# Waits of the first two stages of a fused decoder layer reordered: pooled evictions, loads, pooled tiles

## The chip, the cores and the metric

The kernel runs on one core of a Trainium2 chip. The metric is the device time of one execution in microseconds (us), as the median of several runs. A profile of one execution was taken by the hardware profiler; its times are those of that execution. Engines are named as in the profile: PE is TensorE (PEld its weight loads), DVE is VectorE, ACT is ScalarE, POOL is GpSimd, SP is SyncE, which here only issues transfers.

## What is computed

One layer of a decoder for a prompt of 2048 tokens and a group of 64 sample tokens (8 sequences of 8), in float32: an adaptive normalisation, an input projection whose 1024 columns feed two mixers side by side (a causal multi-scale pooling mixer and an S5 state-space mixer), an output projection with a gated residual, a second normalisation, and a hierarchical mixture of experts. Cut to what the change touches:

```
mod = silu(c) @ w_ada + b_ada;  sh1, sc1, g1, sh2, sc2, g2 = split(mod, 6)
u   = modulate(rmsnorm(x, n1), sh1, sc1) @ w_in
pool_out = ((trailing means of u[:, :512] over 2/4/8/16 tokens) - u[:, :512]) @ pool_w * pool_scale
ssm: h_t = a * h_{t-1} + B u_t (complex diagonal, 32 groups of 64 states); y = Re(C h) + D u
ssm_out = gelu(y) * sigmoid(gelu(y) @ glu_w + glu_b)
x  = x + g1 * (concat(pool_out, ssm_out) @ w_out)
h2 = modulate(rmsnorm(x, n2), sh2, sc2)
x  = x + g2 * moe(h2);  y = rmsnorm(x, final_norm_g)
```

## The kernel before, in words

Every engine has its program written out by hand, and engines wait for each other by semaphores. A float32 product is made of three matmuls (lines 126, 127, 128): each operand is split into a high and a low part, the high one by a copy on ACT, the low one by a subtraction on DVE.

**First stage ("front", 0 to 346 us).** Four blocks `b` of 512 tokens, eight steps `m` in each. In a step PE makes one product of 24 matmuls (`product`, bank psM, two of them), then eight small matmuls of the second ada projection (`ada_second`, line 550, weights `raw2` in two buffers). In the steps of `POOL_AT` it also multiplies a pooled tile into the single bank psC (`pooled_product`, line 631), which waits until ACT has scaled the pooled tile before it into `pst` (`pooled_out`, line 774; its transfer to `mix_d` in line 776). In others it fills small tables: kk (line 619, `KK_AT`), vb (line 609). POOL makes the pooled tiles; DVE makes tables by rotations (lines 859 to 867). ACT evacuates each product (`evac`, lines 746 and 752) and in the last block also issues half of the state-input stores (line 758). SP's program loops over the same steps: stores of the state input `ust` (443), loads of the state input `U` (`last_load` 409, `fetch` 427), the early part of table `VB` (429), the ada weights (353), stores of tables (374, 380, 384), and, with the last step, the output weights `wp_raw` (`out_weights`, 415), whose high half ACT copies (837). At the end PE multiplies state inputs by tables (line 713, 16 pairs) and DVE copies the results to `H` (1044). A barrier ends the stage.

**Second stage ("middle", 346 to 694 us).** DVE makes the low halves of the output weights (`out_lo`, 1898) and of the tiles that come from the pooling mixer (`m_split`, 1796), a table `rho` (1902), and eight half scans (`scan`, lines 1806 to 1825), two for each `y`. PE follows the list `SEQ`: `p1 t` is the pooled half of tile t's output projection (`pool_half`), `pool q` a pooled product of sample tokens, `y q` the state-space output (`outputs`, 1452 and 1456), then the gate products (`glu`). ACT follows the same list: it copies the high half of tile t (`m_split`, 1625), two `p1` ahead. Then a loop over 16 tiles of 128 tokens and one of samples follows: SP loads a tile of x and its partial sums (`tile_load`, 1308 and 1312) and stores the result (`store`, 1318 and 1320); DVE adds the residual (`residual`, 1861 to 1865), normalises (1876, 1881), and makes the low half of the gate's input (`g_split`, 1835); PE makes the rest of the projection, the gate and a transpose. Router weights and rows for the sample tile are loaded by SP ahead of that loop (1381 to 1391), behind a wait for two memsets (`r_zero`), then the state output of the third block (`g_load(2)`, 1300).

**Third stage (694 to 1196 us).** Routing and experts, which the change does not touch.

The buffers that set the order around the change are few: one bank psC with one staging tile `pst`; two buffers for ada weights; two slots each for `mraw`, `xt` and `part`. SP issues its transfers in program order, so each waits for those ahead of it.

```
POOL_AT = {2: 0, 3: 1, 4: 2, 6: 3}
def pooled_product(b, q): ... pe.wait_ge(s["p_evac"], n)
SEQ = [("p1", 0), ("p1", 1), ("pool", 0), ("p1", 2), ("pool", 1), ("pool", 2), ("pool", 3), ("y", 0), ("p1", 3), ...
```

## Time and profile before

| what | value |
|---|---|
| device time, three runs | 1196.57, 1196.64, 1199.83 us; median 1196.64 |
| profiled execution | 1198.03 us, its span 1196.2 us |
| busy, share of the span | PE 1090.0 us (91%), DVE 770.9 (64%), ACT 506.9 (42%), POOL 270.9 (23%) |
| PE's granted clock, mean | 0.966 of full speed |
| HBM | 169.36 MB read, 75.84 MB written |

The span is the stretch from the first to the last instruction; 1.83 us of the profiled execution lie outside it. A clock of 1.00 is 2.4 GHz, 0.50 is 1.2 GHz. In a timeline the bracket behind an instruction gives the idle time before it and what ended it; "issue" means that nothing the profile shows ended it. "SPq" and "ACTq" rows are transfers that an engine issues: start, and how long the issue took. "xN" counts the instructions that a row gathers. A matmul's row gives its time from start to end; since matmuls are pipelined, the distance of the starts (0.23 us for 128x512 at full clock) is what counts.

### The profile page before, as it was taken

To read this page: it belongs to the slowest core of one execution; us is meant where nothing else is said; L and a number is where in the kernel's file an instruction comes from. 1 tells how busy PE (TensorE), PEld (TensorE's weight loads), DVE (VectorE), ACT (ScalarE), POOL (GpSimd) and SP (SyncE) were. 2 spreads that over 40 slices of the span, in tenths; PEclk is the share of its full clock that TensorE was granted. 3 is DMA by queue.
4 is the path that set the end of the run, shared out by engine and by line. 5 is a ranking of instruction groups with operands and counts; after the bars stand their busy time and mean duration, and the time that the engine had idled before them with its cause. 6 is when DMAs were issued, how large, how long until landed. Compare 5 with 4: busy or idle time off the path is not lost. (4 is left out here: it accounts for less than half of the span.)

```text
span 1196.2 us, 18291 instructions
## 1 busy us (share of the span) xinstructions
PE 1090.0 (91%) x5541; PEld 807.9 (68%) x5542; DVE 770.9 (64%) x1276; ACT 506.9 (42%) x715; POOL 270.9 (23%) x331
## 2 busy tenths in 40 slices
PE   4799999997978989998999988999999999999991
PEld 2356767675645767776888646877777777788750
DVE  5555565647589993367887778555676555555375
ACT  5233232321113334445665334555565444445372
POOL 0046261716014000000000002333333322223312
PEclk9799999999888999998999999999999999999996
DMA  9824645547477539565766565897789777775597
GB/s 286 298 104 115 188 131 166 155 143 250 116 205 169 175 118 258 190 163 214 246 223 218 194 229 204 249 290 216 213 256 284 212 213 221 215 205 110 105 377 296
DMA packets 173109, 245.71 MB, mean 205 GB/s; under 512 B 70720, under 2 KB 128784, under 8 KB 170183
## 3 DMA queue, kind: packets, MB, share of 16 engines
q1 hardware_dynamic: 147273, 178.22, 46.6%
q0 software_dynamic: 13536, 48.66, 16.6%
q10 hardware_dynamic: 12246, 18.14, 4.5%
q8 instruction: 30, 0.49, 0.2%
q14 instruction: 24, 0.20, 0.0%
HBM read 169.36 MB, written 75.84 MB: 205 GB/s over the span
## 5 line engine op out<-in xcount | busy, mean ns | idle before, releaser
L126 PE MATMUL experts_psGU<-weights_we_hi,experts_x_hi 128*128 (+1 forms) x344 | 143.0, 416 | 2.5 <-issue 1.3
L128 PE MATMUL experts_psGU<-weights_we_lo,experts_x_hi 128*128 (+1 forms) x344 | 136.0, 395 | 0.0
L127 PE MATMUL experts_psGU<-weights_we_hi,experts_x_lo 128*128 (+1 forms) x344 | 135.8, 395 | 0.0
L126 PE MATMUL front_psM<-front_hT_hi,front_w_hi 128*128 128x512 f32 x256 | 108.2, 423 | 0.9 <-DVE front_hT_lo L998 0.9
L127 PE MATMUL front_psM<-front_hT_hi,front_w_lo 128*128 128x512 f32 x256 | 102.1, 399 | 0.0
L128 PE MATMUL front_psM<-front_hT_lo,front_w_hi 128*128 128x512 f32 x256 | 101.8, 398 | 0.0
L2485 POOL DMA_INDIRECT acc_d<-experts_o_sb,experts_to_col x40 | 67.9, 1696 | 129.9 <-issue 69.9
L126 PEld LDWEIGHTS experts_psGU<-weights_we_hi,experts_x_hi 128*128 128x128 f32 x344 | 64.6, 188 | 28.1 <-issue 15.0
L2656 DVE TENSOR_TENSOR experts_x_lo<-experts_psX,experts_x_hi 128x1024 fp32r<-128x1024 f32 x42 | 51.4, 1225 | 37.5 <-ACT experts_x_hi L2549 37.5
L2646 DVE TENSOR_TENSOR weights_we_lo<-weights_we_raw,weights_we_hi (+1 forms) x64 | 75.5, 1220 | 0.0
L128 PEld LDWEIGHTS experts_psGU<-weights_we_lo,experts_x_hi 128*128 128x128 f32 x344 | 64.5, 188 | 15.5
L127 PEld LDWEIGHTS experts_psGU<-weights_we_hi,experts_x_lo 128*128 128x128 f32 x344 | 64.8, 188 | 11.8
L2104 POOL MEMSET routing_prio<- 128x1 f32 x4 | 0.3, 98 | 320.3 <-POOLq L117 320.0
L126 PE MATMUL experts_psD<-weights_wd_hi,experts_hT_hi 128*128 x172 | 71.8, 418 | 0.1
L2662 DVE SCALAR_TENSOR_TENSOR experts_hid<-experts_sg_e,all_gate,experts_psGU 128x256 f32<-128x256 f32 x43 | 20.7, 480 | 74.9 <-ACT experts_sg_e L2555 74.9
L127 PE MATMUL experts_psD<-weights_wd_hi,experts_hT_lo 128*128 x172 | 68.1, 396 | 0.0
L2675 DVE TENSOR_TENSOR experts_o_sb<-experts_psD,experts_g2r 128x1024 f32<-128x1024 f32 x43 | 52.6, 1224 | 23.7 <-PE experts_psD L128 23.7
L128 PE MATMUL experts_psD<-weights_wd_lo,experts_hT_hi 128*128 x172 | 67.8, 394 | 0.0
L126 PE MATMUL middle_psO<-front_wp_hi,middle_mp_hi 128*128 128x512 f32 (+1 forms) x136 | 55.1, 405 | 6.1 <-DVE middle_mp_lo L1796 6.0
L126 PEld LDWEIGHTS front_psM<-front_hT_hi,front_w_hi 128*128 128x128 f32 x256 | 49.0, 191 | 16.4 <-issue 3.6
L2555 ACT ACTIVATE experts_sg_e<-experts_psGU 128x256 f32<-128x256 f32 x43 | 16.5, 384 | 102.1 <-PE experts_psGU L128 102.1
L126 PE MATMUL middle_psO<-middle_ws_hi,middle_m_hi 128*128 128x512 f32 (+1 forms) x136 | 55.9, 411 | 1.3 <-DVE middle_m_lo L1852 1.3
(514 smaller groups left out, 2559.5 us busy)
## 6 DMA issues: line engine op xcount, KB each, us to landing
front_raw<-in_w_ada SPq DMA_DIRECT2D x32, 512.0 KB, 4.0
weights_we_raw<-in_exp_w_gate SPq DMA_DIRECT2D x16, 1024.0 KB
weights_we_raw<-in_exp_w_up SPq DMA_DIRECT2D x16, 1024.0 KB
weights_wd_raw<-in_exp_w_down SPq DMA_DIRECT2D x16, 1024.0 KB, 13.2
front_xraw<-in_x_prompt SPq DMA_DIRECT2D x4, 2048.0 KB, 9.5
front_raw<-in_w_ada SPq DMA_DIRECT2D x8, 1024.0 KB, 14.8
part_d<-middle_ev ACTq DMA_DIRECT2D x16, 512.0 KB, 4.2
middle_xt<-in_x_prompt SPq DMA_DIRECT2D x16, 512.0 KB, 4.2
```

What stands on the lines that cost most here:

```text
L126: pe.matmul(out, l_hi, r_hi, start=start, stop=False)
L127: pe.matmul(out, l_lo, r_hi, start=False, stop=False)
L128: return pe.matmul(out, l_hi, r_lo, start=False, stop=stop)
L2104: pool.memset(prio[:, j:j + 1], float(4 - j)).then_inc(con, 1)
L2485: pool.indirect_dma_start(acc_d, bass.IndirectOffsetOnAxis(tc[:, u, :], 0), osb[:, u, :], None, compute_op=ALU.add).then_inc(added, 16)
L2555: act.activation(sg[:], psG[:, u, 0:FH], ACT.Silu).then_inc(sg_ok, 1)
L2646: dve.tensor_tensor(w_lo[:, u, q, :], wraw[:, u, q, :], w_hi[:, u, q, :].bitcast(F32), ALU.subtract).then_inc(wlo, 1)
L2656: dve.tensor_tensor(x_lo[:, u], psX[:].rearrange("p (k n) -> p k n", k=KD), x_hi[:, u].bitcast(F32), ALU.subtract).then_inc(xlo, 1)
L2662: dve.scalar_tensor_tensor(out=hid[:, u, :], in0=sg[:], scalar=R.gate[:, bass.ds(t, 1)], in1=psG[:, u, FH:2 * FH], op0=ALU.mult, op1=ALU.m ...
L2675: dve.tensor_tensor(osb[:, u, :] if to is None else to, psD[:], g2r[:, u, :], ALU.mult).then_inc(oev, 1)
```

## The change

It has six parts.

1. ACT's `pooled_out` of a pooled tile stands ahead of the next product's `evac`, no longer behind it.
2. In the last block, SP issues the last piece of the state input ahead of the output weights, and the early load of `VB` in step 4, no longer in step 0 behind the load of `U`.
3. `mraw` has a fixed place, and its first two loads are issued at the end of the first stage's program, no longer at the start of the second.
4. DVE makes the first two splits, and all four `out_lo`, before it fills `rho`.
5. `p1 3` goes ahead of `pool 3` and `y 0`. The split of tile 3 stands inside the second half scan on DVE; ACT makes the split of tile 4 behind `pool 3`.
6. SP's router and sample-row loads, with their wait, stand behind the first `store` and `tile_load(2)`.

```diff
@@ -268,6 +269,8 @@
         wp_in, wp_h = T.wp_in, T.wp_h = [k.sem("fr_" + n) for n in ("wp_in", "wp_h")]
+        T.m_in = [k.sem(f"m_in{i}") for i in range(2)]
+        mraw = T.mraw = k.at("mraw", [P, 2, QH, P], MRAW_AT)
         raw1_in = [k.sem(f"fr_raw1_in{i}") for i in range(4)]
@@ -425,6 +428,8 @@
                     sp.dma_start(U[:, :, 0:c1], u_d[:, :, 0:c1]).then_inc(s["u_last"], 16)
+
+                def fetch_vb():
                     sp.wait_ge(tst_out[1], 16 * VB_KEEP)
@@ -442,10 +447,10 @@
                                              ust[:, m % 2, i * CB:(i + 1) * CB]).then_inc(ust_out[m % 2], 16)
+                            if b + 1 == NBLK:
+                                last_load(m)
                             if b + 1 == NBLK and m + 1 == KD:
                                 out_weights()
-                            if b + 1 == NBLK:
-                                last_load(m)
                         if 8 * b + m + 2 < 8 * NBLK:
@@ -454,6 +459,8 @@
                             fetch()
+                        if m == 4 and b + 1 == NBLK:
+                            fetch_vb()
                         if m == 0 and b >= 1:
@@ -479,6 +486,9 @@
                 sp.wait_ge(s["p_out"], 16 * QH * NBLK)
+                for t in range(2):
+                    sp.dma_start(mraw[:, t], mix_d[0:HALF, t * P:(t + 1) * P].rearrange("(q p) n -> p q n", p=P)
+                                 ).then_inc(T.m_in[t], 16)
                 sp.wait_ge(s["cl_out"], 16 * NCK)
@@ -808,6 +818,8 @@
                     for m in range(KD):
+                        if m - 1 in POOL_AT:
+                            pooled_out(b, POOL_AT[m - 1])
                         evac(b, m)
@@ -823,8 +835,6 @@
                             table(vb_fill(2 * b + VB_AT[m - 1]), BLK, 1)
-                        if m - 1 in POOL_AT:
-                            pooled_out(b, POOL_AT[m - 1])
                         if m - 1 in KK_AT:
@@ -1130,11 +1140,12 @@
 P1_END = 5
-SEQ = [("p1", 0), ("p1", 1), ("pool", 0), ("p1", 2), ("pool", 1), ("pool", 2), ("pool", 3), ("y", 0), ("p1", 3),
+SEQ = [("p1", 0), ("p1", 1), ("pool", 0), ("p1", 2), ("pool", 1), ("pool", 2), ("p1", 3), ("pool", 3), ("y", 0),
        ("p1", 4), ("y", 1), ("p1", 5), ("p1", 6), ("y", 2), ("p1", 7), ("p1", 8), ("y", 3), ("fin", 0), ("p1", 9),
...
 GLUS = QH * (NBLK + 1)
+SPLITS = {2: [], 3: [], 4: [5, 6]}
 LEAD = QH + 1
@@ -1194,7 +1205,9 @@
         yst.append(k.over("yst2", [P, 2, NCH], "nprow"))
-        mraw = k.sb(st, "mraw", [P, 2, QH, P])
+        mraw = T_.mraw
+        assert k.top == MRAW_AT
+        k.hold(st, "mraw", MRAW_AT, 2 * QH * P * 4)
         mp_hi = k.sb(st, "mp_hi", [P, 2, QH, P], F32R)
@@ -1319,8 +1333,6 @@
 
-                for t in range(2):
-                    m_load(t)
                 sp.dma_start(sprow[:], a["state_pool"][0].rearrange("b j c -> (b j) c")).then_inc(s["smp_in"], 16)
@@ -1377,24 +1389,25 @@
                         sp.dma_start(n2[:], a["norm2_g"].broadcast_to([P, D])).then_inc(s["rows_in"], 16)
-                sp.wait_ge(s["r_zero"], 2)
-                sp.dma_start(rw[:, :, 0:4], a["router_w1"][0].rearrange("(k p) n -> p k n", p=P)).then_inc(s["rw_in"], 16)
...
-                for dst, c0 in ((g1, 2 * D), (a2, 4 * D), (sh2, 3 * D)):
-                    sp.dma_start(dst[0:TS, 1, :], mod_d[1:ROWS, c0:c0 + D].unsqueeze(1)
-                                 .broadcast_to([NSEQ, LSEQ, D])).then_inc(s["rw_in"], 16)
                 g_load(2)
...
                         tile_load(t + 2)
+                    if t == 0:
+                        sp.wait_ge(s["r_zero"], 2)
+                        sp.dma_start(rw[:, :, 0:4], a["router_w1"][0].rearrange("(k p) n -> p k n", p=P)).then_inc(s["rw_in"], 16)
...
+                        for dst, c0 in ((g1, 2 * D), (a2, 4 * D), (sh2, 3 * D)):
+                            sp.dma_start(dst[0:TS, 1, :], mod_d[1:ROWS, c0:c0 + D].unsqueeze(1)
+                                         .broadcast_to([NSEQ, LSEQ, D])).then_inc(s["rw_in"], 16)
                     if t in (3, 7):
@@ -1731,8 +1744,8 @@
                         pool_half(n)
-                        if n + 2 < NT:
-                            m_split(n + 2)
+                        for t in SPLITS.get(n, [n + 2] if n + 2 < NT else []):
+                            m_split(t)
                         if n == 9:
@@ -1743,6 +1756,8 @@
                         pooled_out(n)
+                        if n == QH - 1:
+                            m_split(4)
                     elif what == "y":
@@ -1796,7 +1811,7 @@
 
-                def scan(q, half):
+                def scan(q, half, between=None):
                     ks = slice(q * QP, (q + 1) * QP)
@@ -1810,6 +1825,8 @@
                     ch.link(tt(vt[:, 1, :, 1:], t[2], t[3], ALU.subtract))
+                    if between is not None:
+                        m_split(between)
                     for i in range(2):
@@ -1899,16 +1916,16 @@
                 out_lo(1)
-                dve.tensor_copy(rho[:, :, 1:], sm[:, 6, :].unsqueeze(2).broadcast_to([P, PAIRS, HC]))
-                ch.link(dve.memset(rho[:, :, 0:1], 0.0))
                 m_split(0)
...
                 m_split(1)
+                dve.tensor_copy(rho[:, :, 1:], sm[:, 6, :].unsqueeze(2).broadcast_to([P, PAIRS, HC]))
+                ch.link(dve.memset(rho[:, :, 0:1], 0.0))
                 late = 2
...
                     for half in range(2):
-                        scan(q, half)
+                        scan(q, half, 3 if q == 0 and half == 1 else None)
                         if half == 1:
@@ -1916,7 +1933,9 @@
                             dve.sem_inc(s["h_ready"], 1)
-                        if late < 9:
+                        if q == 0 and half == 1:
+                            late += 1
+                        elif late < 9:
                             m_split(late)
```

How instructions move, in program order. ACT in the first stage, steps 2 to 5 of the first block; `zu` and `ust` are evacuated products, `pst` the scaled pooled tile. Before:

```order
L746 COPY front_zu<-front_psM 128x512
L774 ACTIVATE front_pst<-front_psC,front_pscale 128x512
L776 DMA mix_d<-front_pst 128x512
L738 ACTIVATE front_hf<-front_psT,front_B_111,front_A_110 128x512 x2
L752 COPY front_ust<-front_psM 128x64x8
L774 ACTIVATE front_pst<-front_psC,front_pscale 128x512
```

and after:

```order
L784 ACTIVATE front_pst<-front_psC,front_pscale 128x512
L786 DMA mix_d<-front_pst 128x512
L756 COPY front_zu<-front_psM 128x512
L748 ACTIVATE front_hf<-front_psT,front_B_111,front_A_110 128x512 x2
L784 ACTIVATE front_pst<-front_psC,front_pscale 128x512
L786 DMA mix_d<-front_pst 128x512
L762 COPY front_ust<-front_psM 128x64x8
```

The scaling and its transfer stand one evacuation earlier in each of the four steps.

SP at the end of the first stage, from the last step's stores on; `u_d` and `mix_d` are buffers in HBM. Before:

```order
L443 DMA u_d<-front_ust 8x16x64 x4
L415 DMA front_wp_raw<-in_w_out 128x4x512 x2
L409 DMA front_U<-u_d 128x8x64
L384 DMA cl_d<-front_CLst 256x1x288
L477 DMA u_pool<-front_tail 128x4x15
```

and after:

```order
L448 DMA u_d<-front_ust 8x16x64 x4
L412 DMA front_U<-u_d 128x8x64
L418 DMA front_wp_raw<-in_w_out 128x4x512 x2
L387 DMA cl_d<-front_CLst 256x1x288
L484 DMA u_pool<-front_tail 128x4x15
L370 DMA mod_d<-front_modA 9x256 x4
L383 DMA kk_d<-front_tst 16x128 x4
L490 DMA front_mraw<-mix_d 128x4x128 x2
```

The last piece of the state input has changed places with the output weights, and the two loads of `mraw` are the last transfers of the stage.

SP at the start of the tile loop; `rw` are router weights, `gf` the state output, the three rows `64x1x1024` the sample rows, `acc_d` and `h_d` the stored tile. Before:

```order
L1391 DMA middle_g_3841<-mod_d 64x1x1024
L1391 DMA middle_a_3842<-mod_d 64x1x1024
L1391 DMA middle_sh_3843<-mod_d 64x1x1024
L1300 DMA middle_gf<-g_d 128x8x64 x4
L1318 DMA acc_d<-middle_xt 128x1024
L1320 DMA h_d<-middle_h_3844 128x1024
L1308 DMA middle_xt<-in_x_prompt 128x1024
L1312 DMA middle_part<-part_d 128x1024
```

and after:

```order
L1314 DMA middle_gf<-g_d 128x8x64 x4
L1332 DMA acc_d<-middle_xt 128x1024
L1334 DMA h_d<-middle_h_3846 128x1024
L1322 DMA middle_xt<-in_x_prompt 128x1024
L1326 DMA middle_part<-part_d 128x1024
L1399 DMA middle_rw<-in_router_w 128x8x4
L1401 DMA middle_rw<-in_router_w 128x8x4 x4
```

The state output, the first store and tile 2's loads now stand ahead of all sixteen router and sample-row loads.

## Rows read from the trace of the kernel before

**Rows 1.** Waits of PE over the whole run; columns: us in all, times, longest.

```profile
PE front_psC L631 <- ACT front_pst L774: 10.8, 7, 5.0
PE middle_psX L126 <- DVE middle_g_lo L1835: 6.4, 2, 5.1
...
PE front_psT L713 <- DMA front_U<-u_d: 2.8, 1, 2.8
```

**Rows 2.** Timeline of PE, block 1; start us, us, instruction, count [idle before it <-releaser].

```profile
152.25 0.64 PE L550 MATMUL front_psA<-front_raw,front_cT 128*32 128x256 f32 x8
...
159.46 0.64 PE L550 MATMUL front_psA<-front_raw,front_cT 128*32 128x256 f32 x8
...
171.18 0.63 PE L619 MATMUL front_psX<-front_CLst,front_Bb 64*16 64x128 f32 x16
```

**Rows 3.** Busy time by stretch, engines, PE's granted clock, DMA share, GB/s.

```profile
347.00:400.00 53.00, 43.01 (x189) 32.63 (x190) 51.37 (x73) 14.88 (x27) 17.85 (x20) 0.87 0.71 179
422.00:443.70 21.70, 20.16 (x97) 14.38 (x97) 21.24 (x33) 6.41 (x13) 0.00 (x0) 1.00 0.40 123
...
553.00:559.00 6.00, 5.88 (x14) 4.71 (x15) 5.63 (x7) 3.29 (x5) 0.00 (x0) 0.50 0.37 124
```

**Rows 4.** Timeline of ACT, block 3 and the output weights.

```profile
299.91 0.69 ACT L774 ACTIVATE front_pst<-front_psC,front_pscale 128x512 f32<-128x512 f32 x1 [3.66 <-issue]
...
338.81 3.89 ACT L837 CAST front_wp_hi<-front_wp_raw 128x1024 fp32r<-128x1024 f32 x4 [8.80 <-DMA front_wp_raw<-in_w_out]
```

**Rows 5.** Timeline of PE, block 3.

```profile
286.35 1.08 PE L550 MATMUL front_psA<-front_raw,front_cT 128*32 128x256 f32 x8 [2.69 <-DMA front_raw<-in_w_ada]
287.36 2.07 PE L631 MATMUL front_psC<-front_pooled,front_pw 128*128 128x512 f32 x2
...
295.10 0.64 PE L550 MATMUL front_psA<-front_raw,front_cT 128*32 128x256 f32 x8
...
310.82 0.64 PE L550 MATMUL front_psA<-front_raw,front_cT 128*32 128x256 f32 x8
```

**Rows 6.** Timeline of SP's queue in block 3.

```profile
268.64 6.96 SPq L429 DMA_DIRECT2D front_VB<-vb_d  x1
...
277.33 0.36 SPq L353 DMA_DIRECT2D front_raw<-in_w_ada  x1
...
329.72 1.08 SPq L415 DMA_DIRECT2D front_wp_raw<-in_w_out  x2
332.20 0.37 SPq L409 DMA_DIRECT2D front_U<-u_d  x1
```

**Rows 7.** Timeline of DVE, last rotation, first instruction of the second stage, one split.

```profile
309.76 0.42 DVE L867 TENSOR_TENSOR front_E<-front_t 128x256 f32<-128x256 f32 x1
...
346.68 2.36 DVE L1898 TENSOR_TENSOR middle_wp_lo<-front_wp_raw,front_wp_hi 128x1024 fp32r<-128x1024 f32 x2 [0.54 <-PEq L300]
...
400.28 0.69 DVE L1796 TENSOR_TENSOR middle_mp_lo<-middle_mraw,middle_mp_hi 128x512 fp32r<-128x512 f32 x1 [1.09 <-ACT middle_mp_hi L1625]
```

**Rows 8.** Timeline of SP's queue at the start of the tile loop.

```profile
519.27 0.38 SPq L1381 DMA_DIRECT2D middle_rw<-in_router_w  x1
...
527.53 6.96 SPq L1300 DMA_DIRECT2D middle_gf<-g_d  x4
534.53 0.82 SPq L1318 DMA_DIRECT2D acc_d<-middle_xt  x1
...
540.30 0.37 SPq L1312 DMA_DIRECT2D middle_part<-part_d  x1
```

**Rows 9.** Timeline of DVE in the tile loop.

```profile
525.15 1.22 DVE L1865 TENSOR_TENSOR middle_xt<-middle_xt,middle_tmp 128x1024 f32<-128x1024 f32 x1
...
546.11 1.23 DVE L1861 TENSOR_TENSOR middle_tmp<-middle_psO,middle_part 128x1024 f32<-128x1024 f32 x1 [3.92 <-issue]
...
557.81 1.23 DVE L1861 TENSOR_TENSOR middle_tmp<-middle_psO,middle_part 128x1024 f32<-128x1024 f32 x1
```

**Rows 10.** Timeline of PE in the tile loop.

```profile
553.12 0.77 PE L126 MATMUL middle_psX<-middle_g_hi,middle_gw_hi 128*128 128x512 f32 x1 [5.07 <-DVE middle_g_lo L1835]
```

22 lines of the change are left out of this document (12 added, 10 removed).

## The prediction

> **What bounds the kernel now.** I read the waits of PE first, then each of its long waits in the timeline of the engine that ends it. PE is busy nearly throughout, so a microsecond is won where PE stands still or runs at its lower clock, and only if no other engine sets the end of that stretch. PE waits 10.8 us in seven places for the scaled copy of the single pooled bank, 6.4 us for the low half of the gate's input, 2.8 us for the last piece of the state input [rows 1]. In the first stage PE sets the pace: a step of block 1 is 7.21 us long from one ada product to the next (159.46 − 152.25) [rows 2], and PE works through nearly all of it. In the second stage, up to the last output product of the scans, DVE sets it: 51.37 of 53 us busy from 347 to 400, and 21.24 of 21.7 from 422 to 443.7 [rows 3]. Then comes a loop over tiles of 128 tokens in which DVE and PE are close to each other. Routing and experts get the same work later or earlier, nothing else; I carry the shift through.
>
> **Blocks 0 to 2, ACT's order.** ACT scaled a pooled tile only after the evacuation of the next product, so the bank psC came free one product late. Six of the seven waits, 10.8 − 5.0 = 5.8 us, belong to these three blocks (two each) [rows 1]. With the scale put ahead, ACT needs the pooled product alone, which ends a whole product before the next pooled product is due: 7.21 us against 0.69 us of scaling [rows 2, 4]. ACT's evacuation of the product moves back by the scale, 0.69 us [rows 4]; its bank is one of two, so PE does not see it. **−5.8 us**; bounds −4 (a third of the waits turn out to be for the pooled tile itself, which GpSimd makes) and −5.8.
>
> **Block 3, three effects.** (a) The load of the early state-input table VB takes SP 6.96 us to issue, and the weights for the next ada product stand behind it: issued at 277.33, PE goes on at 286.35, 9.0 us later, after 2.69 us of waiting [rows 5, 6]. With VB out of the way they leave up to 6.96 us sooner, and 2.69 are missing: −2.69. (b) After that wait PE runs slowly: the pooled product's two matmuls take 2.07 us. That step is 295.10 − 286.35 = 8.75 us against 7.21: −1.54 [rows 2, 5]. (c) In the last block ACT also issues four state-input stores behind each evacuation, so the scale starts at 299.91 and PE waits 5.00 us, then works at half clock [rows 4, 5]. This step is 310.82 − 295.10 = 15.72 us. A normal one is 7.21 plus the kk table's fill, which block 1 did in about 0.6 [rows 2]: −7.91. Together **−12.1 us**.
>
> What is late next? DVE's table rotations end at 309.76 + 0.42 = 310.18 [rows 7], and the last kk fill, which uses them after about 2.5 us of DVE's packing (six to eight of its 0.42 us operations, an estimate), is wanted by PE at about 313 when all 12.1 us are gone. That is a margin of only 0.3 us. VB, now issued in the middle of the block, must land before the 16 state-input products begin, and holds SP for another 6.96 us there. So I keep an end of −8 for this term. The other end is −12.1: PE has no more to give.
>
> **The end of the first stage.** The last piece of the state input is now loaded before the output weights, so PE's 2.8 us wait goes [rows 1]. But the weights then leave SP at about 332.57 (behind the load at 332.20, 0.37 long) where they left at 329.72: +2.85 [rows 6]. ACT's casts of them started at 338.81 after 8.80 us of waiting for that transfer and took 3.89, to 342.70 [rows 4]; all else shifted alike, they end at 345.55. The stage ended 0.54 us ahead of DVE's first instruction of the next, 346.68, so at 346.14 [rows 7]. The gain is therefore not 2.8 but 346.14 − 345.55 = **−0.6 us**: the weights become the last to arrive. Bounds −3 (the transfer goes faster without the state input beside it, and DVE's end decides) and +0.5.
>
> **The scans.** Two first loads of pooled tiles go out before the stage's barrier and the first splits come before the copy of the decay table. PE's first product starts sooner, but DVE executes the same instructions as before from 346.68 to the fourth output product, and is busy 97 to 98% of it [rows 3, 7]. PE has room: 20.16 us of work in the 21.7 us of a scan pair [rows 3]. The move of the fourth pooled product and of the splits only reorders hidden work. **0 us**; the bounds are −1.1, the one stall of DVE for ACT's half of a split (400.28, 1.09) [rows 7], and +1.1, the same stall at a new place, since one split now stands inside a scan.
>
> By the Trainium skill (TensorE: Matmul & The Clock Gate, What's actually happening) the throttled clock is the default state of PE, and activity releases it. The reorder leaves PE idle ahead of the second output product, at full clock before. By that rule PE would start it at half clock and be some 3 us later there; the stretch behind a wait, 553 to 559 at a clock of 0.50, agrees [rows 3]. With DVE as the cover the sum stays; without it the sum would be 3 us smaller.
>
> **The tile loop.** SP's queue held sixteen router and sample-row loads from 519.27, behind a wait, then the state-output load (527.53, 6.96 us), and only then the first store at 534.53 [rows 8]. Its tile was ready at 525.15 + 1.22 = 526.37 [rows 9]. The load of tile 2's partial sums follows the store and issues at 540.30; DVE starts on it at 546.11 after 3.92 idle, shown as "issue" because the transfer's end is not matched [rows 8, 9]. So DVE could have started at 542.2, and PE's gate product, at 553.12 after 5.07, hangs on the same chain [rows 10]. If the state-output load takes the place of the router loads, it is out by 519.27 + 6.96 = 526.2 at the latest, the store goes at 526.4, its second part at some 532, tile 2's sums leave at about 533 and land 5.8 us on, at 539: early enough. The whole 3.92 of this wait goes. The router loads then take SP 527.53 − 519.27 = 8.3 us, so tile 1's store leaves at about 541.7 and tile 3's sums land at about 554.3; without any wait DVE would want them at 557.81 − 3.92 = 553.9 [rows 9]. I take off 0.1 to 0.4 for that, and give none for PE's half-clock stretch, since DVE sets the pace. **−3.8 us**; bounds 0 (the wait only moves to tile 3) and −6.9, the 3.92 and the 3.0 us that half a clock costs in 553 to 559 [rows 3].
>
> **Sum.** 5.8 + 12.1 + 0.6 + 0 + 3.8 = 22.3 us off the profiled execution's 1198.03 (span 1196.2): 1175.7. The median, 1196.64, lies 1.39 below that execution, so 1196.64 − 22.3 = **1174.3 us**. About 0.3%, 3.6 us, can be told from no change.
>
> **Rivals.**
> - *Block 3 is taken over* by DVE's rotations or by SP's queue around the moved VB load (the margin is 0.3 us on the one; on the other, 6.96 us of issue fall among steps of 7.2 us). Against it: both have to be later than I reckon by more than a margin, and DVE's rotations themselves are not touched. Price 4 of the 12.1: 1178.3. Chance 0.16.
> - *The wait in the tile loop moves on to tile 3*, where the router loads now stand: 1174.3 + 3.8 = 1178.1. For it: the margin at tile 3 is about −0.4. Against it: a late 0.4 costs 0.4, unless the sixteen small loads land late too. Chance 0.12.
> - *More is won*: the output weights come as fast as before (another 2.4 us), and the tile loop gives its half-clock 3.0 us back: 1168.9. Chance 0.06.
> - *The waits stay*: psC's release was due to the pooled tile from GpSimd, and other loads take VB's place. About 1196.6. The 299.91 row speaks against it: its own idle ends by "issue", behind ACT's store issues [rows 4]. Chance 0.03.
> - *Slower: PE's clock does not come back in the scans.* The new idle ahead of the second output product leaves PE at half clock; its 20.16 us of work become some 40.3 in a 21.7 us window, 18.6 lost. If it lasted for two windows: 1174.3 + 37.2 = 1211.5. It decides from 1.4 windows on (26 us). Against it: after the waits of 2.69 and 5.00 us the eight ada matmuls that took 1.08 take 0.64 again one step later [rows 5]. Chance 0.03.
>
> **How the numbers follow.** The forecast has 0.60. Both first rivals together give 1182; the third 1168.9. From 1168 to 1182 all of these lie inside, and outside are the last two rivals and what each term misses alone, near 0.15 to 0.2. Faster by over 0.3%: 0.60 + 0.16 + 0.12 + 0.06 = 0.94; same 0.03; slower 0.03.
>
> **What would show it.** In the changed profile the wait of psC for ACT's scale is gone or under 1 us, block 3's steps at its second and third pooled product are 7.2 to 7.9 us, and the first stage ends near 346.7 − 18.5 = 328.2. ACT's casts of the output weights are then the last thing before the barrier. The scans take as long as before, the fourth output product falls about 18.5 us earlier, and tile 2's residual starts without a wait. The prediction is wrong if a wait of over 2 us for DVE's tables or a state-input transfer stands in block 3, if tile 3 waits as tile 2 did, or if the half clock reaches further into the scans than one product.

## The result and the profile after

The change is worth a third of what was forecast. In runs side by side the kernel before took 1198.24 us and the changed one **1190.42 us** (medians of four each; the changed ones lie between 1189.87 and 1191.44). The ratio is 0.9931 with a 95% interval of 0.9903 to 0.9959, so the kernel is 0.7% faster. The forecast was 1174.3 us with a range from 1168 to 1182.

The page of the changed kernel, its span and engines:

```profile
span 1188.8 us, 18291 instructions
PE 1088.1 (92%) x5541; PEld 806.6 (68%) x5542; DVE 776.3 (65%) x1276; ACT 508.1 (43%) x715; POOL 271.6 (23%) x331
```

PE does the same work. DVE is busy 5.4 us longer with the same 1276 operations, and that is the first hint: some got slower. One copy, below, is 2.92 us of it; the rest is the balance of splits and rotations in the first stage, some longer and some shorter. I cut both spans at the same six places and compare them with the terms of the sum:

| stretch, up to | before | after | change | forecast |
|---|---|---|---|---|
| an ada product of block 1 | 139.13 | 137.14 | −1.99 | −1.93 (a third of 5.8) |
| the first state-input product | 186.78 | 173.33 | −13.45 | −15.96 (rest of 5.8, and 12.1) |
| the second stage | 20.77 | 22.97 | +2.20 | −0.6 |
| the fourth output product (scans) | 96.98 | 100.49 | +3.51 | 0 |
| the routing stage | 251.26 | 252.59 | +1.33 | −3.8 |
| the end | 501.28 | 502.28 | +1.00 | 0 |
| sum | 1196.2 | 1188.8 | −7.4 | −22.3 |

The kernels below that share the code of the last stretch took 501.0 to 503.4 us for it, so its 1.00 is scatter. The other four gaps are not: kernels below with the changed code took 172.0 to 174.5 us for the second stretch, 21.7 to 23.0 for the third, 99.3 to 102.2 for the fourth and 252.6 to 255.3 for the fifth.

**Blocks 0 to 3.** PE's waits for ACT's scaled tile [rows 1] are gone from the list; four lines that are in the list now (waits of PE, whole run):

```profile
PE middle_psO L126 <- DVE middle_mp_lo L1811: 14.2, 2, 10.0
...
PE middle_psX L1536 <- DVE middle_h L1898: 3.7, 2, 3.4
PE middle_psX L126 <- DVE middle_g_lo L1852: 3.6, 3, 1.4
...
PE front_psA L560 <- DMA front_raw<-in_w_ada: 2.3, 2, 1.8
```

The first grew from 6.0 us in one wait: PE starts earlier in the scans and waits for DVE there, which costs nothing while DVE sets the pace. The second, 0.2 before, stands in the tile loop, behind the wait of tile 3 shown below. The third was 6.4 [rows 1]. The fourth was one wait of 2.69 [rows 5]; its longest now stands in the last step of block 3. The timeline of PE in block 3, after (where [rows 5] stood before):

```profile
271.00 0.64 PE L560 MATMUL front_psA<-front_raw,front_cT 128*32 128x256 f32 x8
...
278.21 0.64 PE L560 MATMUL front_psA<-front_raw,front_cT 128*32 128x256 f32 x8
...
285.43 0.64 PE L560 MATMUL front_psA<-front_raw,front_cT 128*32 128x256 f32 x8
...
293.40 0.64 PE L560 MATMUL front_psA<-front_raw,front_cT 128*32 128x256 f32 x8
...
300.15 0.64 PE L560 MATMUL front_psA<-front_raw,front_cT 128*32 128x256 f32 x8
...
309.22 0.64 PE L560 MATMUL front_psA<-front_raw,front_cT 128*32 128x256 f32 x8 [1.79 <-DMA front_raw<-in_w_ada]
310.47 2.03 PE L723 MATMUL front_psT<-front_U,front_VB 128*64 128x264 f32 x8
```

The first three steps shown take 7.21, 7.22 and 7.97 us. The last two of them took 8.75 and 15.72 before, and the first held the wait of 2.69 [rows 5]: the waits and the half clock are gone, and that is the term of block 3 in full. But the last ada product now waits 1.79 us for its weights (309.22 − 300.15 = 9.07 us for a step of 7.2), and the first state-input products behind it take 2.03 us for eight, where 1.06 is usual a few rows on. SP's queue shows why:

```profile
260.72 10.07 SPq L370 DMA_DIRECT2D mod_d<-front_modA  x4
270.89 0.36 SPq L356 DMA_DIRECT2D front_raw<-in_w_ada  x1
...
292.69 0.58 SPq L434 DMA_DIRECT2D front_VB<-vb_d  x1
294.61 2.68 SPq L448 DMA_DIRECT2D u_d<-front_ust  x4
304.18 0.38 SPq L412 DMA_DIRECT2D front_U<-u_d  x1
...
314.43 2.44 SPq L448 DMA_DIRECT2D u_d<-front_ust  x4
318.29 0.39 SPq L412 DMA_DIRECT2D front_U<-u_d  x1
318.72 1.24 SPq L418 DMA_DIRECT2D front_wp_raw<-in_w_out  x2
```

VB's issue takes 0.58 us in its new place, not 6.96 [rows 6]. The long issue stayed where it was and fell on the next transfers in the row, four small ones, with 10.07 us (9.00 of it the first). So the 6.96 was the queue standing still behind the load of U just ahead (259.85), not the price of issuing VB: in each of the fifteen profiles, those below included, the long issue ends 9.5 to 10.3 us after the issue of that load began, whichever transfer it stands on. The next ada weights left only 1.0 us sooner behind that load (270.89 − 259.85 = 11.04 us, 12.05 before), yet PE goes on at 278.21, 7.3 us later and without a wait, where it was 9.0 us with one: they landed 6.4 us after their issue without VB's transfer beside them, and 9.0 us after it before. VB's price shows in its new place: behind it, the load that waits for the state-input stores to land leaves 304.18 − (294.61 + 2.68) = 6.9 us after their issue has ended. The next weights, stores and loads are late with it, and the output weights leave at 318.72.

**End of the first stage.** ACT, then DVE, after:

```profile
329.25 3.88 ACT L847 CAST front_wp_hi<-front_wp_raw 128x1024 fp32r<-128x1024 f32 x4 [13.27 <-DMA front_wp_raw<-in_w_out]
```

```profile
333.44 2.36 DVE L1915 TENSOR_TENSOR middle_wp_lo<-front_wp_raw,front_wp_hi 128x1024 fp32r<-128x1024 f32 x2 [5.93 <-PEq L303]
...
339.19 4.14 DVE L1923 COPY middle_rho<-tables_sm 128x2048 f32<-128x2048 f32 x1
...
390.54 0.69 DVE L1811 TENSOR_TENSOR middle_mp_lo<-front_mraw,middle_mp_hi 128x512 fp32r<-128x512 f32 x1 [1.87 <-ACT middle_mp_hi L1638]
```

The weights are the last to arrive, as forecast: the casts wait 13.27 us for them, end at 333.13, and DVE has then stood still for 5.93 us.

**Scans.** Busy time in the stretch from the second stage's first DVE instruction to the fourth output product, before and then after (us; PE, PEld, DVE, ACT, POOL busy; PE's clock, DMA share, GB/s):

```profile
346.68:443.66 96.98, 83.61 (x382) 61.58 (x383) 94.16 (x137) 28.90 (x53) 17.85 (x20) 0.93 0.60 164
```

```profile
333.44:433.93 100.49, 85.96 (x382) 63.26 (x383) 97.02 (x138) 27.89 (x51) 18.56 (x20) 0.91 0.57 154
```

DVE still sets the pace. Its busy time rose by 2.86 us, and nearly all of that is one instruction: the copy into `rho`, 4.14 us in the row above and 1.22 us in the kernel before:

```profile
348.95 1.22 DVE L1902 COPY middle_rho<-tables_sm 128x2048 f32<-128x2048 f32 x1
```

GpSimd's row beside it, after:

```profile
338.73 3.52 POOL L1421 MEMSET middle_T<- 128x4096 f32 x1 [48.88 <-DVE middle_wp_lo L1915]
```

The memset is released by the last `out_lo`. Before, `rho` was filled ahead of that; the change puts it behind two splits, onto the memset, and it ends just after it (343.33, memset 342.25).

**Tile loop.** SP, then DVE, after:

```profile
524.04 0.49 SPq L1399 DMA_DIRECT2D middle_rw<-in_router_w  x1
524.58 6.28 SPq L1401 DMA_DIRECT2D middle_rw<-in_router_w  x4
...
535.91 0.45 SPq L1332 DMA_DIRECT2D acc_d<-middle_xt  x1
...
544.12 0.38 SPq L1326 DMA_DIRECT2D middle_part<-part_d  x1
```

```profile
532.58 1.22 DVE L1878 TENSOR_TENSOR middle_tmp<-middle_psO,middle_part 128x1024 f32<-128x1024 f32 x1
...
549.79 1.23 DVE L1878 TENSOR_TENSOR middle_tmp<-middle_psO,middle_part 128x1024 f32<-128x1024 f32 x1 [5.43 <-DMA middle_part<-part_d]
```

Tile 2 starts without a wait, as forecast, and tile 3 waits 5.43 us instead. From tile 0's residual to tile 3's it took 35.18 us before and 36.68 after.

### The profile page after: what moved, and what is told of

Read it like the earlier page. It is cut to its first block and busy times, and to the rows that moved or that the text cites. A ratio compares the mean times of both kernels' runs of the same rounds, so it can differ in the third digit from the quotient of the medians.

```text
span 1188.8 us, 18291 instructions
## 1 busy us (share of the span) xinstructions
PE 1088.1 (92%) x5541; PEld 806.6 (68%) x5542; DVE 776.3 (65%) x1276; ACT 508.1 (43%) x715; POOL 271.6 (23%) x331
## 5 line engine op out<-in xcount | busy, mean ns | idle before, releaser
L127 PEld LDWEIGHTS experts_psGU<-weights_we_hi,experts_x_lo 128*128 128x128 f32 x344 | 64.9, 189 | 11.7
```

What stands on the lines that cost most here:

```text
L127: pe.matmul(out, l_lo, r_hi, start=False, stop=False)
```

## The experiments

In each expectation A is what the trace of the changed kernel suggests and B its rival. Each kernel is the changed kernel with the edit shown. A ratio is to the kernel before on the same chip, with its 95% interval; it is taken over the single runs, so it need not be the quotient of two medians. The changed kernel's own is 0.9931. The part up to block 1 is the same code in most of them and varies by 4 us between runs, so I compare stretches behind it: "front" is the time from that ada product to the second stage, 207.55 us before and 196.30 after. Six kernels with the changed kernel's front (it among them) have 194.0 to 196.5, mean 195.4.

**1. The load of VB in step 2 instead of step 4** (e3_vb_step2).

```diff
-                        if m == 4 and b + 1 == NBLK:
+                        if m == 2 and b + 1 == NBLK:
                             fetch_vb()
```

> The early load of VB is issued in step 2 of the last block instead of step 4. Theory A: the 1.5 MB transfer in step 4 held up the landing of the state-input stores of steps 5 and 6 on the same queues (the load of the state input that waits for them was issued 6.9 us after the stores, 2.1 us before the change), which made SP late to the end of the stage; moved, those loads leave within 3 us of their stores, the output weights leave 3 to 4 us earlier, PE's wait of 1.79 us for the ada weights goes, and the stage ends about 3 us earlier: median about 1187.5. Rival B: the wait for ada weights returns at step 3 or 4, as in the kernel before (2.7 us), and the weights still leave late: median within 1 us of 1190.4.

Measured: 1186.05 us, ratio 0.9878 [0.9851, 0.9906]; front 192.33. SP's queue:

```profile
294.43 2.52 SPq L448 DMA_DIRECT2D u_d<-front_ust  x4
298.98 0.38 SPq L412 DMA_DIRECT2D front_U<-u_d  x1
...
313.90 1.25 SPq L418 DMA_DIRECT2D front_wp_raw<-in_w_out  x1
```

A holds. The load leaves 298.98 − 296.95 = 2.0 us behind the stores, no ada product waits, and the output weights leave at 313.90. The stretch to the first state-input product is 170.91 us, 15.9 below before: the two terms forecast for it (15.96). The four kernels with VB in step 2 have 170.7 to 171.6 there, those with part 1 and VB in step 4 172.0 to 174.5: moving VB was worth what was forecast, but not to step 4.

**2. VB back in step 0** (e13_vb_step0), for what the move by itself is worth.

```diff
                             fetch()
-                        if m == 4 and b + 1 == NBLK:
                             fetch_vb()
```

> The changed kernel with VB's early load directly behind the load of the state input again, in step 0 of the last block. Theory A: the state-input stores of steps 5 and 6 land fast again and the output weights leave as early as with VB in step 2, but PE waits 2 to 4 us for the ada weights of step 3, as before the change; from block 1's ada wait to the second stage 193 to 196 us (196.3 changed, 192.3 with VB in step 2), so that the move of VB to step 4 is worth nothing. Rival B: the ada wait is the larger loss: 198 us or more.

Measured: 1189.73 us, ratio 0.9900 [0.9865, 0.9936]; front 196.68. SP, then PE:

```profile
263.41 7.38 SPq L434 DMA_DIRECT2D front_VB<-vb_d  x1
...
300.06 2.52 SPq L448 DMA_DIRECT2D u_d<-front_ust  x4
304.61 0.38 SPq L412 DMA_DIRECT2D front_U<-u_d  x1
```

```profile
282.09 0.64 PE L559 MATMUL front_psA<-front_raw,front_cT 128*32 128x256 f32 x8 [3.06 <-DMA front_raw<-in_w_ada]
```

The long issue and the wait are back, and the load that left 6.9 us behind its stores follows them by 2.0 us again (304.61 − 302.58). Neither range is met: 196.68 lies 0.7 above A's, and the output weights leave 181.9 us after block 1's ada product, as late as in the changed kernel (181.6) and not at the 176.5 of step 2, as A had it. Measured from step 0, step 4 (mean 195.4) is worth some 1.3 us and step 2 (192.33) some 4.3. The 1.3 is less than the 2.5 us by which the six kernels differ: neither the front nor the median can tell step 0 from step 4.

**3. The output weights issued by ACT, ahead of the last state-input load** (e4_weights_act).

```diff
-                            if b + 1 == NBLK and m + 1 == KD:
-                                out_weights()
...
                         evac(b, m)
+                        if b + 1 == NBLK and m + 1 == KD:
+                            act.wait_ge(s["mm_done"], KD * NBLK)
...
+                                act.dma_start(wp_raw[:, :, c], ...
```

> The output weights are issued by ACT right behind its last state-input stores instead of by SP behind the last state-input load. Theory A: their arrival ends the first stage (ACT's casts began at 329.25 after 13.27 us of waiting); they leave about 7.5 us earlier, ACT's casts end before DVE's last copies at 327.5, and the stage ends 3.5 to 5.5 us earlier, no further since DVE's copies and SP's last table stores then decide: median 1185 to 1187. Rival B: the transfer competes with the last state-input stores and loads, so PE and DVE finish that much later, or the stage's end waits for the pooled tiles' load or table stores at 331 anyway: the gain is under 1.5 us, median about 1189.5.

Measured: 1192.03 us, ratio 0.9913 [0.9886, 0.9939]; front 197.85. PE, then ACT:

```profile
321.99 2.03 PE L714 MATMUL front_psT<-front_U,front_VB 128*64 128x264 f32 x8 [6.26 <-DVE front_H L1051]
```

```profile
321.12 0.27 ACT L766 COPY front_tst<-front_psX 128x128 f32<-128x128 f32 x1 [12.12 <-DMA kk_d<-front_tst]
323.14 3.88 ACT L844 CAST front_wp_hi<-front_wp_raw 128x1024 fp32r<-128x1024 f32 x4 [1.76 <-DMA front_wp_raw<-in_w_out]
```

B holds, and there is no gain at all. ACT's cast starts 12.5 us ahead of the second stage (335.61) where it was 4.2, but the transfer of the weights now delays the small stores beside it. The last of four table stores (`kk_d`) lands 7.2 us after its issue (313.83 to 321.04), where it took 1.7 (313.97 to 315.64). ACT's next copy into that store's tile waits for it, DVE's copies into `H` stand behind that copy, and so PE stands still for 6.26 us and then takes 2.03 us for eight products. The last piece of the state input is late too: its load leaves 4.1 us behind its stores (317.66 to 321.74), where it was 1.4, but no product waits for it. DVE ends the stage 1.5 us later than in the changed kernel (197.85 against 196.30).

**4. Weights ahead of the last load again** (e8_swap_back).

```diff
-                            if b + 1 == NBLK:
-                                last_load(m)
                             if b + 1 == NBLK and m + 1 == KD:
                                 out_weights()
+                            if b + 1 == NBLK:
+                                last_load(m)
```

> The changed kernel with the output weights issued ahead of the last piece of the state input again. Theory A: the arrival of the weights ends the stage; they leave 1.8 us earlier (the load that waits for its stores no longer stands in front), and the second stage starts 1 to 1.8 us earlier than with the swap, although PE waits again 2 to 3 us for the last state-input piece: median about 1.5 us lower than the changed kernel's. Rival B: the state input decides again, the second stage starts at the same time or up to 2 us later.

Measured: 1189.84 us, ratio 0.9909 [0.9876, 0.9943]; front 195.75. PE waits for the load again:

```profile
324.26 1.11 PE L723 MATMUL front_psT<-front_U,front_VB 128*64 128x264 f32 x8 [4.05 <-DMA front_U<-u_d]
```

B holds: no difference. Two transfers, either order: the one behind ends the stage at about the same time.

**5. The scaled pooled tile behind the evacuation again** (e6_pool_back), part 1 undone.

```diff
-                        if m - 1 in POOL_AT:
-                            pooled_out(b, POOL_AT[m - 1])
                         evac(b, m)
...
+                        if m - 1 in POOL_AT:
+                            pooled_out(b, POOL_AT[m - 1])
```

> The changed kernel with ACT's pooled_out put back behind the next product's evacuation; all else as changed. Theory A: the six waits of blocks 0 to 2 (5.8 us) come back, and the wait of 5.0 us with its half-clock stretch in block 3 (7.9 us together): the state-input products begin about 13 us later than in the changed kernel (310.5), the second stage starts 10 to 13 us later than 333.4, median 1201 to 1204, so that this part alone is worth more than the whole change. Rival B: with PE later, SP and the output weights are no longer late, so only part shows: the second stage starts 6 to 8 us later, median 1196 to 1198.

Measured: 1200.46 us, ratio 1.0006 [0.9989, 1.0022]; front 203.35. PE in block 3:

```profile
297.59 2.04 PE L641 MATMUL front_psC<-front_pooled,front_pw 128*128 128x512 f32 x2 [5.00 <-ACT front_pst L784]
```

Eight such waits are there, 11.6 us in all (seven and 10.8 before), and with them the half clock behind the long one. The state-input products begin 12.1 us later than in the changed kernel (322.53), near A's 13, but the second stage only 9.2 us later (342.67), between A and B. B's reason is seen as well: with PE later, the load follows its stores by 2.0 us though VB is in step 4, and the end of the stage takes 20.1 us. The front is 8.0 us longer than the mean, and the whole gain is gone: without part 1, parts 2 to 6 are together worth nothing.

**6. `rho` ahead of the splits again** (e1_rho_first).

```diff
                 out_lo(1)
+                dve.tensor_copy(rho[:, :, 1:], ...
+                ch.link(dve.memset(rho[:, :, 0:1], 0.0))
                 m_split(0)
...
                 m_split(1)
-                dve.tensor_copy(rho[:, :, 1:], ...
-                ch.link(dve.memset(rho[:, :, 0:1], 0.0))
```

> The copy of the decay table rho is put back ahead of the first split on DVE; all else as in the changed kernel. Theory A: it took 4.14 us instead of 1.22 because it now falls into GpSimd's memset of T, and DVE sets the pace of the scans, so 2.9 us come back: the stretch from the start of the second stage to the third output product goes from 78.8 to about 75.9 us, the median from 1190.4 to about 1187.5. Rival B: GpSimd's memset merely slows whichever DVE instruction lies beside it, so the loss moves to the first scan; the stretch stays above 78 and the median within 1 us of 1190.4.

Measured: 1186.83 us, ratio 0.9887 [0.9859, 0.9915]; scans 96.66 us, where the changed kernel has 100.49. DVE:

```profile
335.47 1.22 DVE L1919 COPY middle_rho<-tables_sm 128x2048 f32<-128x2048 f32 x1
```

A holds: one copy, put four instructions earlier, gives back 3.8 us, more than the 99.3 to 102.2 of the kernels with the changed scans leave open. Its own 2.92 us are most of that; the stall of 1.87 us for ACT's half of a split is gone too, for a reason that no run singles out.

**7. The memset later, `rho` where the change put it** (e14_memset_later). What was still open was whether `rho` is slow for its place or for the memset.

```diff
                 pool.wait_ge(s["wp_l"], 4)
+                pool.wait_ge(s["pmlo"], 3)
                 pool.memset(T[:], 0.0).then_inc(s["t_zero"], 1)
```

> The changed kernel, rho where the change put it, but GpSimd's memset of T also waits for the third split on DVE, so that it no longer lies beside the copy of rho. Theory A: the copy was slowed by the GpSimd memset beside it; it takes 1.2 us again instead of 4.1. Rival B: the copy is slow for a reason of its own place (what it reads was just written, or the loads that land then); it still takes about 4 us, with GpSimd idle.

Measured: 1192.74 us beside 1196.02 before, one run of each. POOL, then DVE:

```profile
350.82 3.51 POOL L1422 MEMSET middle_T<- 128x4096 f32 x1 [61.41 <-DVE middle_mp_lo L1812]
```

```profile
352.42 0.69 DVE L1825 TENSOR_TENSOR middle_rt<-front_H,front_E 128x512 f32<-128x512 f32 x1
353.14 1.22 DVE L1826 COPY middle_vt<-front_H 128x8 f32<-128x8 f32 x1
```

`rho` takes 1.22 us again in its new place. Another copy, of 128x8, now stands beside the memset: it takes 1.22 us, up to the memset's end (354.36, memset 354.33), where its twin in the scan before takes 0.17. The product before it, also beside the memset, keeps its 0.69. So it is the memset, and in these rows it stops the copies and not the two-operand products. The time is no gain: the scans take 103.87 us. What GpSimd does behind the memset is now late, and PE stands still for 6.99 us (to 358.09) ahead of its product of the tile that GpSimd makes; that this is the whole of the loss is not shown.

**8. The second stage's order back** (e7_seq_back), part 5 undone.

```diff
-SEQ = [..., ("pool", 2), ("p1", 3), ("pool", 3), ("y", 0),
+SEQ = [..., ("pool", 2), ("pool", 3), ("y", 0), ("p1", 3),
-SPLITS = {2: [], 3: [], 4: [5, 6]}
+SPLITS = {}
```

> The changed kernel with the order of the second stage's products and splits put back (p1 3 behind y 0, no split inside the second half scan); all else as changed. Theory A: this part only reorders work that DVE's scans hide, at best it carries a stall of 1 to 2 us for ACT's split from one place to another: from the start of the second stage to the fourth output product 99.5 to 101 us (100.5 changed), median within 1.5 us of the changed kernel's. Rival B: it brought PE work forward that is missing now: the stretch is 3 us longer or more.

Measured: 1188.01 us, ratio 0.9885 [0.9848, 0.9922]; scans 99.65 us, in A's range, 0.84 less than changed and inside the 99.3 to 102.2 of the kernels with the changed order. The stall of DVE for ACT's half of the split is 0.96 us, as before the change [rows 7], where the new order has 1.87. The ratio's interval overlaps the changed kernel's. Part 5 is worth nothing that these runs can tell.

**9. Router loads back ahead of the loop** (e5_router_back), part 6 undone.

```diff
+                sp.wait_ge(s["r_zero"], 2)
+                sp.dma_start(rw[:, :, 0:4], ...
...
                         tile_load(t + 2)
-                    if t == 0:
-                        sp.wait_ge(s["r_zero"], 2)
...
```

> The changed kernel with the router and sample-row loads back ahead of the third block's state-output load and the first store. Theory A: the move only carried the wait from tile 2 (3.9 us) to tile 3 (5.4 us); undone, tile 2 waits about 4 us again, tile 3 does not, and from tile 0's residual to the last the loop takes 156.2 us as before the change instead of 157.4: median about 1 us lower than the changed kernel's. Rival B: the move was worth its 3.9 us and something else took it: the loop gets 3 us longer.

Measured: 1187.31 us, ratio 0.9896 [0.9867, 0.9924]. DVE:

```profile
536.93 1.22 DVE L1877 TENSOR_TENSOR middle_tmp<-middle_psO,middle_part 128x1024 f32<-128x1024 f32 x1 [4.57 <-issue]
548.62 1.23 DVE L1877 TENSOR_TENSOR middle_tmp<-middle_psO,middle_part 128x1024 f32<-128x1024 f32 x1
```

A holds: tile 2 waits 4.57 us again, tile 3 does not. From tile 0's residual to the last tile's it is 156.8 us, and 157.35 in the changed kernel: part 6 only moved the wait.

**10. Router loads spread over tiles 1 to 4, one group each; sample rows at tile 0** (e2_router_spread).

```diff
+                    if 1 <= t < 5:
+                        g = t - 1
+                        sp.dma_start(rw[:, :, 4 + 4 * g:8 + 4 * g], ...
...
-                        pe.wait_ge(s["rw_in"], 16 * 16)
+                        pe.wait_ge(s["rw_in"], 16 * 13)
```

> The sixteen router and sample-row loads no longer stand in one piece behind the first store: the three sample rows stay there, the thirteen router loads are spread over the next four tiles. Theory A: in the changed kernel they held SP for 11.8 us and the second store with them, so tile 3's partial sums came 5.43 us late; spread, neither tile 2 nor tile 3 waits for partial sums, and the end of the tile loop comes 4 to 5 us earlier: median about 1186. Rival B: the loop is bound by PE and DVE anyway and takes the wait back by its end; the wait of 5.43 vanishes, the end of the loop moves by less than 1.5 us: median about 1189.5.

Measured: 1191.92 us, ratio 0.9947 [0.9919, 0.9975]. Neither holds. Both waits for partial sums are gone (from tile 2's residual to tile 3's it takes 11.80 us, 11.70 before), but PE:

```profile
571.01 3.64 PE L1550 MATMUL middle_psX<-middle_h2T,middle_rw 128*32 128x128 f32 x64 [8.43 <-DMA middle_rb<-in_router_b]
```

The router's first product, behind tile 3, needs every group, and the last left SP at 566.84, behind tile 4's load. Too late by 8.43 us; the gain is lost one place further on.

**11. Three edits together** (e9_three): VB in step 2, `rho` first, and the router loads over tiles 1 to 3 (two groups, one, one), sample rows at tile 0.

```diff
+                    for g in ((), (0, 1), (2,), (3,))[t] if t < 4 else ():
+                        sp.dma_start(rw[:, :, 4 + 4 * g:8 + 4 * g], ...
```

> Three things together on the changed kernel: the copy of rho ahead of the first split, VB's early load in step 2, and the sample rows behind the first store with the thirteen router loads spread over tiles 1 to 3 (over tiles 1 to 4 the last of them came 8.43 us late for PE's first router product). Theory A: the terms add: second stage from about 329.7, 74.7 us to the third output product, no wait for partial sums or router loads over 1 us, the loop 5 us shorter than 157.4: median about 1190.4 - 3.5 - 4 - 5 = 1178, some 1 us more or less. Rival B: the loop is PE's, so the 5 us are taken back: about 1183.

Measured: **1176.77 us** (1174.78 to 1181.66), ratio 0.9824 [0.9788, 0.9859].

A holds, and `rho` takes 1.22 us again (328.74). Front 191.34 (the second stage starts at 326.46), scans 96.74, from there to routing 247.46. Against the kernel before that is −16.2, −0.2 and −3.8 us; the forecast of the same stretches was −16.56, 0 and −3.8. This kernel beats both.

**12. and 13. On that kernel, two parts undone.** The first loads of `mraw` back at the second stage (e11_three_mraw_back, part 3), and the weights ahead of the last load (e12_three_swap_back, the diff of the fourth experiment):

```diff
-                for t in range(2):
-                    sp.dma_start(mraw[:, t], ...
...
+                for t in range(2):
+                    m_load(t)
```

> The kernel of the three things together (rho first, VB in step 2, router loads over tiles 1 to 3) with the first two mraw loads back at the start of the second stage. Theory A: with rho ahead of the first split DVE has 3.6 us of work before it needs them, against 3 us that load and ACT's split took before the change, so the early load is worth under 0.7 us: the stretch to the third output product stays at 74.7 us within 0.7, the median within 1.5 us of 1176.8. Rival B: the first split waits for its load, and 2 us or more are lost.

> The kernel of the three things together with the output weights issued ahead of the last state-input piece again. Theory A: the swap only chooses which of the two transfers ends the stage (195.8 us against 196.3 from block 1's ada wait to the second stage with it undone in the changed kernel); the same here, 190.5 to 192.5 us (191.3 with the swap), median within 1.5 us of 1176.8. Rival B: with SP no longer late the state input arrives much later beside the weights, and the stage is 2 us longer or more.

Measured: 1176.21 us, ratio 0.9801 [0.9765, 0.9836], and 1178.47 us, ratio 0.9805 [0.9770, 0.9840]. Part 3 is worth nothing: scans 96.97. The order of weights and load stays open within 2 us: the front is 193.37, 0.9 above A's range, against 191.34 with the new order, but the ratios do not differ.

## Why the prediction was wrong

Of the 22.3 us forecast, 14.9 are missing between the two profiled executions: 2.5 in block 3, 2.8 at the end of the first stage, 3.5 in the scans, 5.1 in the tile loop and 1.0 of scatter in the last stretch. The prediction's own sign of being wrong, a wait at tile 3, is there.

- **Blocks 0 to 2: right.** −1.99 for the first two waits where the term gives −1.93, no such wait is left, and undoing this part alone costs the whole gain.
- **Block 3, −12.1: met, and then 1.9 given back.** The steps that held the three effects are shorter by 2.77 (9.98 to 7.21), 1.53 and 7.75 us, where I had priced 2.69, 1.54 and 7.91. But the last step grew by 1.86 (7.21 to 9.07). Two clauses failed. That VB "takes SP 6.96 us to issue", so that the weights behind it could leave up to 6.96 us sooner, gave the right size for effect (a) by a wrong reason: the queue stood still there with or without VB, the weights left 1.0 us sooner, and what VB cost was their landing (9.0 us with it beside them before and 9.5 in the second experiment, 6.4 without). For the same reason "holds SP for another 6.96 us there" failed: issue took 0.58, and VB delayed the landing of the stores beside it. With VB in step 2 the stretch is met (170.91). The first rival, a takeover by SP's queue around VB, is thus what happened, at 1.9 us here and about as much again at the stage's end.
- **End of the first stage, −0.6: +2.2.** The mechanism is right: the weights end the stage. Two sizes are off. They left 4.0 us later than the trace of before gave (318.72 against about 314.7), through VB as the first experiment shows (313.90, front 192.33 where the six kernels with the changed front have 194.0 to 196.5); and they needed 10.5 us from issue to cast (318.72 to 329.25) where 9.1 stood in the rows of before [rows 4, 6]. In the other kernels it was 8.6 (the sixth experiment) to 11.7 (the first), so this term needed bounds 3 us apart for the landing alone.
- **Scans, 0: +3.5.** "DVE executes the same instructions as before" was true, and that each keeps its duration was assumed without a look at what GpSimd does at the new place. 2.92 us are `rho`'s copy, 0.78 the longer stall at the split (1.87 against 1.09), which my bound of +1.1 had foreseen. The half clock that was weighed there cost nothing that shows. In the changed kernel the second output product ran at a granted clock of 1.00 (388.8 to 392.0) behind a wait of 1.50 us, and the third at 0.56 (412.2 to 415.5) behind 3.28. With `rho` back the second had 0.72 (386.0 to 392.0) behind 4.26, and the scans took 96.66 all the same: DVE covers it, as assumed.
- **Tile loop, −3.8: +1.3.** The rival "moves on to tile 3" happened; it had a chance of 0.12, and its price of 3.8 was too low: the stretch lies 5.1 off. The step that failed took SP's time for the router loads from the old place, 8.3 us. At the new one they took 535.91 − 524.04 = 11.9 (two of them alone 3.13 and 1.86), and from tile 1's store to the load of tile 3's sums it was 8.2 us (544.12) where I had taken 6.8. Sums that should have come 0.4 us late came 5.43 late. With the loads spread so that none is late for its user, the term was met (the eleventh experiment).

So what was forecast for the three stretches that the change shapes was there to be had: −20.2 us in the kernel with three edits, and −20.4 in the sum. But three of the six moves put something in the way of something else.

## What to carry to other kernels

A moved transfer or instruction has to be priced at its new place with its neighbours: what the transfers beside it will land, what the queue behind it feeds, and what the engine next door is doing at that moment. An issue time of several microseconds was here the state of the queue, not the cost of the row on which it stood; ask which large load is ahead of it. After a move that takes a wait away, look for the same wait one tile, one step or one transfer further on before counting the gain.

## What was not expected of the hardware

A DVE copy stood still as long as GpSimd's memset ran: `rho` took 4.14 us instead of 1.22, and a copy of 128x8 took 1.22 us instead of 0.17. Products of two operands beside the memset kept their 0.68 or 0.69, but for one right behind the held copy, which took 1.14 and ended with it. The kernel before shows this too, POOL and then DVE:

```profile
353.39 3.52 POOL L1408 MEMSET middle_T<- 128x4096 f32 x1 [49.14 <-DVE middle_wp_lo L1898]
```

```profile
355.65 0.68 DVE L1809 TENSOR_TENSOR middle_rt<-front_H,front_E 128x512 f32<-128x512 f32 x1
356.37 0.57 DVE L1810 COPY middle_vt<-front_H 128x8 f32<-128x8 f32 x1
```

The copy ends with the memset (356.94 and 356.91), at 0.57 us for 0.17 of work: small enough to pass unread.

Beside GpSimd operations that read their input, the products do take longer, and the kernel before shows that as well. From 346.68 to 443.66, more than eighty products of 128x512 with no GpSimd operation beside them took 0.68 or 0.69 us. Seventeen beside its copies, sums and scalings took 0.68 to 0.97, half of them 0.81 or more. One of them, DVE and then POOL:

```profile
362.47 0.96 DVE L1823 TENSOR_TENSOR middle_rt<-middle_gt,front_E 128x512 f32<-128x512 f32 x1
```

```profile
362.07 0.81 POOL L1417 TENSOR_TENSOR middle_ws<-middle_zs 128x176 f32<-128x176 f32 x1
```

The Trainium skill (SBUF — State Buffer, SBUF: two separate sides) states an exclusive lock: a DVE operation in a two-port mode and a GpSimd operation share a pair of ports, and the one that comes second waits for all of the other, while a DVE operation with two SBUF inputs is held only by a GpSimd operation that reads SBUF. The rows agree for the copies and for the products beside a memset, which reads nothing. They agree in kind for the products beside operations that read; that these wait for all of the other is not shown, since they lost 0.3 us at most (0.97 against 0.68).

The second thing is the long issue. Behind the load of U, which is 3200 KB, whichever transfer came next took 7 to 10 us to issue: VB (1536 KB) 6.96 and 7.38 us, the four modulation rows (9 KB each) 10.07 together.
